# Eight gate and up rows of a feed-forward tile moved among the last embedding blocks, in a weight ring of 37 slots

**Profile.** How to read it: one execution, slowest core, us unless ns; L and a number is a source line. 1 busy time by engine, 2 the same in 40 slices (tenths; PEclk the granted TensorE clock), 3 DMA queues, 4 the chain that set the end, 5 groups by cost and what they waited for, 6 DMA issues and landing times.

```text
span 5532.2 us, 76181 instructions; the slowest of 8 cores (5514.2 to 5532.2 us)
## 1 busy us (share of the span) xinstructions
PE 5405.2 (98%) x24736; PEld 2458.5 (44%) x25240; DVE 2220.1 (40%) x2690; ACT 1596.4 (29%) x2696; POOL 723.7 (13%) x1483
## 2 busy tenths in 40 slices
PE   7999999999999999988999999999999999999998
PEld 3444444444444444433444444444444444444444
DVE  1333322767322222392222223777744422222228
ACT  1222222333211112261211122666633322111124
POOL 1100001111100000162000001111211110000013
PEclk9999999999999999999999999999999999999999
DMA  9332335665521122798211125232487671111158
GB/s 191 97 86 81 84 82 118 136 152 131 131 70 46 46 61 65 159 281 177 73 46 50 60 66 133 70 70 69 87 182 180 169 149 64 65 46 51 59 135 255
DMA packets 562121, 591.45 MB, mean 107 GB/s; under 512 B 411856, under 2 KB 428240, under 8 KB 561744
## 3 DMA queue, kind: packets, MB, share of 16 engines
q1 hardware_dynamic: 532064, 482.70, 30.6%
q0 software_dynamic: 29680, 103.85, 12.1%
HBM read 373.64 MB, written 217.06 MB: 107 GB/s over the span
## 4 chain that ended last, share of the span: by engine, by line
PE 92%; DMA 3%; issue 1%; SPq 1%; DVE 1%; ACT 1%; POOL 0%; another core or an unknown queue 0%; DVEq 0%; POOLq 0%; ACTq 0%
PE ps L785 43%; PE ps L799 22%; PE ps L821 6%; PE ps L1013 4%; PE ps L918 4%; PE ps L925 4%; PE ps L1000 3%; PE ps L860 2%; DMA wring<-wpk 2%; PE ps L834 2%; PE ps L985 1%; PE ps L976 1%; SPq L1555 1%; PE ps L987 0%; DMA xs<-xb 0%
## 5 line engine op out<-in xcount | busy, mean ns | idle before, releaser
L785 PE MATMUL ps<-scr,wring 128*128 128x512 bf16 x11040 | 2430.0, 379 | 32.9 <-DMA wring<-wpk 13.7
L785 PEld LDWEIGHTS ps<-scr,wring 128*128 128x128 bf16 x11264 | 1101.9, 98 | 1355.7 <-issue 32.8
L799 PE MATMUL ps<-wring,scr 128*128 128x512 bf16 x5519 | 1223.2, 380 | 20.4 <-DMA wring<-wpk 14.5
L1285 DVE TENSOR_TENSOR scr<-scr,ps 128x512 bf16<-128x512 f32 x704 | 483.0, 687 | 1674.7 <-PE ps L785 1613.1
L1116 ACT ACTIVATE scr<-ps 128x512 f32<-128x512 f32 x704 | 419.1, 596 | 1790.5 <-PE ps L785 1699.6
L799 PEld LDWEIGHTS ps<-wring,scr 128*128 128x128 bf16 x5632 | 551.2, 98 | 687.8 <-issue 29.9
L1399 POOL TENSOR_SCALAR stat<-stat 128x1 f32<-128x1 f32 x512 | 179.0, 350 | 4103.6 <-ACT junky L1134 2912.1
L1220 DVE SCALAR_TENSOR_TENSOR ps<-ps,stat,gr 128x1024 f32<-128x1024 f32 x192 | 248.1, 1292 | 885.7 <-POOL stat L1402 885.7
L1211 DVE SCALAR_TENSOR_TENSOR xo<-xb,stat,gr 128x1024 bf16<-128x1024 f32 x256 | 328.4, 1283 | 353.6 <-POOL stat L1402 331.0
L1134 ACT ACTIVATE junky<-ps 128x1024 bf16<-128x1024 f32 x192 | 196.3, 1022 | 944.7 <-PE ps L799 650.2
L1062 ACT ACTIVATE junkx<-xb 128x1024 bf16<-128x1024 f32 x256 | 269.5, 1053 | 520.0 <-DVE xb L1224 513.8
(11 more groups left out here) (72 smaller groups left out, 2942.9 us busy)
## 6 DMA issues: line engine op xcount, KB each, us to landing
xs<-xb SPq DMA_DIRECT2D x224, 512.0 KB, 2.8
xb<-xs SPq DMA_DIRECT2D x224, 512.0 KB, 6.9
wring<-wpk POOLq DMA_DIRECT2D x190, 512.0 KB, 13.7
xn<-xo SPq DMA_DIRECT2D x252, 256.0 KB, 2.6
xb<-x SPq DMA_DIRECT2D x64, 512.0 KB, 6.6
os<-wring SPq DMA_DIRECT2D x32, 512.0 KB, 3.1
y<-xb SPq DMA_DIRECT2D x32, 512.0 KB, 4.1
gr<-norm_g SPq DMA_DIRECT2D x16, 512.0 KB, 12.8
```

The costliest lines, as they stand in the source:

```text
L785: ins = pe.matmul(psum[:, b + g], wt[:, k * P:(k + 1) * P], xn[0][:, k], start=k == 0, stop=k == KC - 1)
L799: ins = pe.matmul(psum[:, b + hf], hid[:, f, n * P:(n + 1) * P], wt[:, hf * 512:(hf + 1) * 512], start=f == 0, stop=f == FC - 1)
L1285: dve.tensor_tensor(out=hid[:, s[3]], in0=sg[c % 2], in1=psum[:, b + 1], op=ALU.mult).then_inc(S["hh"], 1)
```

**Old kernel.**

| | us |
|---|---|
| median of 3 runs | 5534.79 |
| profiled execution | 5533.78 |
| its span, slowest core (of 5514.2 to 5532.2) | 5532.2 |
| TensorE matmul busy | 5405.2 (98%) |
| VectorE, ScalarE, GpSimd busy | 2220.1, 1596.4, 723.7 |
| granted TensorE clock, mean of this core | 0.995 |

**Task.**

```python
for i in range(2):                                   # layer 0: conv mixer, layer 1: retention
    h = swiglu(rmsnorm(x, g1), w_gate1, w_up1, w_down1)      # 1024 -> 2816 -> 1024
    x = x + 0.5 * rmsnorm(h, g2)
    x = x + rmsnorm(mixer_i(rmsnorm(x, g3)), g4)
    h = swiglu(rmsnorm(x, g5), w_gate2, w_up2, w_down2)
    x = x + 0.5 * rmsnorm(h, g6)
    gate = sigmoid(rmsnorm(x, g7) @ ple_w_gate[i])           # the embedding
    x = x + rmsnorm((p[i] @ ple_w_proj[i]) * gate, g8)
# swiglu(x) = (silu(x @ w_gate) * (x @ w_up)) @ w_down;  x: 4096 x 1024 per core
```

**Change tried.** The gate and up rows 0 to 7 of tile 0 of sub-layer 4 are put into the list of steps behind the embedding's steps 26 to 33 (blocks 26 to 31 and two steps that hold only what is left of the blocks' vector work). Their input tile and their hidden rows get a room of 4 ring slots, `x1`, since the usual places still hold embedding data; the tile's input is loaded at step 20, and that of tile 1 at the embedding's step 28. The ring grows from 34 to 37 slots, and the area in which GpSimd's DMA descriptors are made is set to 4096 bytes per partition. The room stands in the plan of the ring ahead of the feed-forward's weights, so it takes one of the five turns at which the embedding puts a ring entry on the list.

```diff
-NSLOT = 34
+NSLOT = 37
+EARLY = 8
+EARLY_TILES = ((4, 0),)
...
     plan.extend(("s", ("px", 0, t), 3, 2) for t in range(NPX))
+    plan.append(("s", ("x1", 4), 4, 4))
     w(4, ffn_units(1, 1))
...
             for f in range(FC):                     # ffn()
-                for g in (0, 1):
-                    need_unit(("gu", w, l, f, g))
-                add("gu", i, t, f)
-                if end:
+                if not ((i, t) in EARLY_TILES and f < EARLY):
                     for g in (0, 1):
-                        done(("gu", w, l, f, g))
-                tick()
+                        need_unit(("gu", w, l, f, g))
+                    add("gu", i, t, f)
+                    if end:
+                        for g in (0, 1):
+                            done(("gu", w, l, f, g))
+                    tick()
...
                 if n == 1 and not last and t < NT - 3:      # ple()
                     pump(1, None, True)
+                if not last and n == 0 and t == NT - 3:
+                    need_unit(("x1", i + 1))
+                    add("xn", i + 1, 0)
             add("pe", i, s)
+
+            f = s - (NBLK + 2 - EARLY)
+            if not last and 0 <= f < EARLY:
+                for g in (0, 1):
+                    need_unit(("gu", 1, l + 1, f, g))
+                add("gu", i + 1, 0, f)
...
-            add("xn", i + 1, nx_tile)
+            add("xn", i + 1, 1 if (i + 1, nx_tile) == (4, 0) else nx_tile)
...
-    nc = bass.Bass("TRN2", target_bir_lowering=False)
+    nc = bass.Bass("TRN2", target_bir_lowering=False, dynamic_dma_scratch_size=4096)
...
+    x1 = {i: room_b16(("x1", i), 0, KC, TT) for i, t in EARLY_TILES}
+    h1 = {i: room_b16(("x1", i), 8192, EARLY, TT) for i, t in EARLY_TILES}
+
+    def hidden(i, t, f):
+        return h1[i][:, f] if (i, t) in EARLY_TILES and f < EARLY else hid[:, f]
```

More of the change, by code:

```diff
@@ L214, in ffn @@
             if not end:
-                add("xn", i, t + 1)
+                if (i, t + 1) != (4, 1):
+                    add("xn", i, t + 1)
             else:
@@ L233, in ffn @@
                     tick(not (end and quiet))
+            if (i, t) in EARLY_TILES:
+                done(("x1", i))
     def conv(i, nxt):
@@ L424, in xn_buffer @@
     if kind == "ffn":
-        return 0
+        return 2 if (i, tag) == (4, 0) else 0
     if kind == "conv":
@@ L447, in __init__ @@
         self.pair, self.freed = {}, []
-        xbs, xouts, xns = [], [0] * 4, [0, 0]
+        xbs, xouts, xns = [], [0] * 4, [0, 0, 0]
         def take(key, *frees):
@@ L575, in room_left @@
             return [("pm", self.pm[sub_of("ple", int(name[1]), 0), NBLK - 1])]
+        if name[0] == "x1":
+            return [("dn", self.dn[name[1], dict(EARLY_TILES)[name[1]], NB - 1])]
         if name[0] == "px":
@@ L742, in build @@
     s_xno = [enter(nc.semaphore("s_xno%d" % j)) for j in range(2)]
-    s_xni = [enter(nc.semaphore("s_xni%d" % j)) for j in range(2)]
+    s_xni = [enter(nc.semaphore("s_xni%d" % j)) for j in range(3)]
     s_px = [enter(nc.semaphore("s_px%d" % j)) for j in range(NPX)]
@@ L773, in gate_up @@
             b = pair_of(("gu", i, t, f))
-            if f == 0 and (i, t) != (0, 0):
+            xt = x1[i] if (i, t) in EARLY_TILES else xn[0]
+            if f == 0 and (i, t) == (0, 1) and (0, 1) in EARLY_TILES:
+                pe.wait_ge(S["fx"], 2 * NB)
+            elif f == 0 and (i, t) != (0, 0):
                 s, n = C.xn[i, t]
@@ L784, in gate_up @@
                 for k in range(KC):
-                    ins = pe.matmul(psum[:, b + g], wt[:, k * P:(k + 1) * P], xn[0][:, k], start=k == 0, stop=k == KC - 1)
+                    ins = pe.matmul(psum[:, b + g], wt[:, k * P:(k + 1) * P], xt[:, k], start=k == 0, stop=k == KC - 1)
                 ins.then_inc(S["up" if g else "gate"], 1)
@@ L798, in down @@
                 for hf in range(2):
-                    ins = pe.matmul(psum[:, b + hf], hid[:, f, n * P:(n + 1) * P], wt[:, hf * 512:(hf + 1) * 512],
+                    ins = pe.matmul(psum[:, b + hf], hidden(i, t, f)[:, n * P:(n + 1) * P], wt[:, hf * 512:(hf + 1) * 512],
                                     start=f == 0, stop=f == FC - 1)
@@ L1284, in vector @@
                 dve.wait_ge(S["sg"], c)
-                dve.tensor_tensor(out=hid[:, s[3]], in0=sg[c % 2], in1=psum[:, b + 1], op=ALU.mult).then_inc(S["hh"], 1)
+                dve.tensor_tensor(out=hidden(*s[1:]), in0=sg[c % 2], in1=psum[:, b + 1], op=ALU.mult).then_inc(S["hh"], 1)
             elif k == "post":
@@ L1521, in load_xn @@
             if kind == "ffn":
-                if tag > 0:
+                if b == 2:
+                    room_free(("x1", i))
+                elif (i, tag) == (4, 1):
+                    sp.wait_ge(S["pm"], C.pm[i - 1, (NT - 1) * NB - 1])
+                elif tag > 0:
                     sp.wait_ge(S["up"], C.gu[i, tag - 1, FC - 1])
@@ L1554, in load_xn @@
             stored(i, t)
-            sp.dma_start_transpose(out=xn[b], in_=xn_d[t * TT:(t + 1) * TT, :]).then_inc(s_xni[b], 16)
+            sp.dma_start_transpose(out=x1[i] if b == 2 else xn[b], in_=xn_d[t * TT:(t + 1) * TT, :]).then_inc(s_xni[b], 16)
         def load_px(l, t):
```

**Predicted.** TensorE was taken to bound the kernel, so only its waits counted: 40 us added, 7.8 and about 4 saved, up to 6 by a larger ring, some overlap, about +18 us. Forecast 5552 us, range 5536 to 5568.

**Outcome.** Change in run time: +0.61%.

The changed kernel takes 5567.4 us in the profiled execution (span 5565.8), and over runs on one chip 1.0061 times the kernel before (95% interval 1.0047 to 1.0075), which is 34 us.

What follows compares the result with a forecast made beforehand.

Steps and rivals of the forecast that it cites:

- The new waits: TensorE at early rows 4 to 7, each behind statistics and a late load: about 10.5, 10.5, 11.8 and 7.6 us, 40 us added.
- The credits: Savings set against the 40 us: 7.8 and about 4 us of waits, up to 6 us by a larger ring, some overlap.
- the sigmoid and input-tile waits: TensorE's waits of 5.0 us for the last sigmoids and 2.8 us for an input tile would go, 7.8 us saved.
- the later weight waits: Weight waits of rows 8 to 13 and the down products stay mostly, about 14 us; about 4 us saved.
- the larger ring: Up to 6 us saved where a larger ring helps.
- an overlap of new waits with old ones: Some of the new TensorE waits overlap the old ones; the prediction gave this no size of its own.
- the bulk of the loads starts only after that: Most weight loads start only after the waits of rows 4 to 7, so later weight waits mostly stay, about 14 us.
- The other side: GpSimd runs far enough ahead that loads of rows 4 to 7 land before use: up to 20 us go, 5515 us.

**Why the prediction was right about the way and wrong about the size.**

The forecast was 5552 us, 17 above the kernel before, in a range of 5536 to 5568. The ratio 1.0061 makes it 34 us, and the times of 5567.4 to 5569.2 us lie at the range's upper end and past it. The forecast was a sum of TensorE's waits: 40 us of new ones, less some 22 us of credits.

**The main cause, as measured.** The weights of early rows 4 to 6 are loaded one at a time and row 7's with the rest. GpSimd issues each of these loads only behind norm statistics: for row 4 those of the embedding block just computed, for rows 5 to 7 those that wait for the row before. TensorE waited 13.05, 11.45, 10.95 and 7.87 us, 43.3 us in all. When the four loads were issued together ahead of row 4, only one wait of 11.68 us stayed in these rows, and the kernel took 1.0019 times the time of before instead of 1.0061. When they were issued early, in the embedding, the way from the first early row to the start of the remaining loads took 56.1 us instead of 91.1. With only the four early rows whose weights were there, it took 5530.56 and 5533.76 us, beside 5531.24 to 5538.33 us for the kernel before. So the late loads in series make the loss: they hold back the start of all loads behind them.

**The new waits: right.** The prediction named these four waits, why they follow one after the other, and gave about 10.5, 10.5, 11.8 and 7.6 us, 40 us; 43.3 us were measured. It took them from an issue-to-use time of 7.3 us and about 4 us for the statistics; measured, a row started 6.95 to 8.56 us behind the issue of its load. While TensorE waited, the DMA engines mostly idled. The stretch with the four waits, in the changed kernel (columns: window, length, busy time and instructions of each engine, then granted TensorE clock, DMA busy share, GB/s):

```profile
core 2: us, PE busy (x) PEld busy (x) DVE busy (x) ACT busy (x) POOL busy (x), PEclk, DMA share, GB/s
...
2487.00:2552.00 65.00, 21.74 (x68) 8.15 (x70) 16.64 (x15) 14.17 (x21) 15.07 (x27) 0.69 0.43 96
```

In the same 65 us the kernel before had TensorE busy for 53.53 us and DMA at 0.96. The Trainium skill's "DMA: Bandwidth & Descriptors", Rules for kernel authors, says to issue a DMA early and wait for it late; this trace agrees, with 7 to 9 us of open latency a load where it is issued right ahead of its use.

**The credits: the step that failed.** Against 40 us the prediction set some 22: 7.8 us for the sigmoid and input-tile waits, about 4 of the later weight waits, up to 6 for the larger ring, and some 4 for an overlap of new waits with old ones. Waits alone first. Besides those shown above, the kernel before has these two in the embedding (us in total, times, longest):

```profile
PE ps L860 <- ACT scr L1166: 8.5, 14, 1.5
PE ps L873 <- DVE scr L1332: 6.3, 3, 2.9
```

From the embedding's start to the end of the tile TensorE waits 37.7 us before and 70.5 us in the changed kernel, 32.8 us more; the rest of the 35.4 us, 2.6 us, is longer work on the same matmuls. The first two credits came about as forecast: the sigmoid and input-tile waits fell by 6.5 us, the later weight waits by 4.9 us. The last two, some 10 of the 17 us that the sum fell short, did not: of the ring 0.7 us show in the changed kernel (below), and no overlap shows, as the four new waits stand there with all of their 43.3 us and the remaining waits grew by 0.9 us. The remaining 7 or so are the four waits, 3 us longer than forecast, the 2.6 us of longer work, and small terms.

Nor could such credits have ended the tile sooner by themselves. The first tile ends by the stream of the other weight loads, which GpSimd issues behind the embedding's last statistics and which lands at one load in 3.6 to 3.7 us: in all six kernels 16.9 to 19.0 us pass from the last load waited for to the end of the tile. The change moves the start of that stream from 2498.62 to 2544.90 us (+46.3), has two loads less in it (its time goes from 103.8 to 93.7 us, -10.1), and the tile's rest is 0.7 us shorter: +35.4 us, which is how much later the tile ends. Rows done ahead enter that sum only through the start and the number of loads. With four early rows the wait for the last sigmoid was down to 0.5 us and four rows fewer were left, but TensorE waited 8.54 us at the next row, and the tile still ended at 2621.79 us, beside 2621.11 before. The prediction had the fact in a clause ("the bulk of the loads starts only after that"), but summed TensorE's waits instead of moving the stream.

**The ring: little or no credit.** With 37 slots and the small descriptor area alone the kernel took 5533.06 and 5537.08 us, beside 5536.04 to 5543.18 us before; two runs can't tell a few us from none. In the retention's output product, the one later place that waits for weights, the changed kernel waits 5.5 us and the kernel before 6.2 us, so 0.7 us of the forecast 6 show there.

**Not counted: the clock.** Behind each long wait TensorE's matmuls ran slower: row 4 took 6.30 us for 16 matmuls, and row 6 took 5.81 us, where a row otherwise takes 3.6 us. The granted clock was 0.56 of full speed in row 4's 6.2 us, 0.61 in row 6's, and 0.50 in the first 4 us of row 7; in the 4 us behind row 4 it was 1.00 again. So most of each of these rows ran at the lower of the two levels, 1.2 GHz instead of 2.4, behind 8 to 13 us in which the engine had stood idle. That lengthens each link of the chain by 2 to 3 us. The kernel before has slow stretches of its own, so that the net cost over embedding and tile is the 2.6 us above.

**The other side.** The way it could have ended faster was that the loads of rows 4 to 7 land in time. Even with these loads issued early the kernel took 1.0015 times the time of before (1.0001 to 1.0029): the four added loads went into an embedding in which the DMA engines were busy for 0.90 to 1.03 of the time, the first early row started 13.1 us later, and the stream started at 2522.98 us. Only the place of the loads differed, and the first early row came later on all eight cores (2461.1 to 2469.5 us, against 2446.3 to 2453.9), so the added loads slowed the embedding. That they did so by way of the DMA engines fits VectorE's longer waits for DMA there (23.5 us, against 12.1), but was not tried by itself.

**What to carry to other kernels.**

A load that is put on a shared list right ahead of its first use is issued when its issuing engine gets there: look at what stands ahead of it in that engine's order, and whether that waits for the very work that the load is for. Where a stage ends by a stream of transfers, the sum is the start of the stream, plus the number of transfers times the time of one, plus what is left to compute behind the last; work moved ahead gains nothing unless the stream starts sooner or gets shorter, and loads moved ahead into a stage whose DMA engines are busy nearly all the time have to be paid there, as the four here were with 13.1 us.

**What was not expected of the hardware.**

With the descriptor area at 4096 bytes GpSimd issued a burst of 28 weight loads in 17.4 us, with 0.4 us of gaps, and in 16.8 us, with 1.5 us of gaps, in the kernel before. The loads landed at 3.6 us each in the changed kernel and 3.7 us before, so the smaller area held up nothing that these runs can show.
